# Gathering the rows of seven of eight experts through a DRAM table instead of by one-hot products

## Chip, cores and metric

The kernel runs on one core of a Trainium2 chip. The metric is the device time of one execution in microseconds (us); lower is better. TensorE multiplies matrices, VectorE (DVE), ScalarE (ACT) and GpSimd (POOL) work on rows, SyncE (SP) issues most DMAs, and sixteen DMA engines move data between DRAM and the on-chip memory SBUF. TensorE writes into eight PSUM banks, from which the other engines drain.

## The reference, cut to what matters

256 tokens of 1024 columns go through two layers. The last part of the second layer is a mixture of experts: each token is sent to its two best of eight experts, each a SwiGLU of inner width 3584, in fp32.

```python
def moe_swiglu(h, w_router, w_gate, w_up, w_down):     # h is the normalized x
    logits = xt @ w_router
    top_logit, top_idx = lax.top_k(logits, 2)
    gates = jax.nn.softmax(top_logit, axis=-1)
    ...
    def expert_block(args):
        tok, e = args
        xb = xt[tok]                                   # the rows of the tokens sent to e
        return (jax.nn.silu(xb @ w_gate[e]) * (xb @ w_up[e])) @ w_down[e]
    ...
    y = segment_sum(y_rows[pos] * gates[:, None], flat_tok)
```

The layers before it (pooling, two kinds of attention, a matrix memory, a dense SwiGLU) are not touched.

## The kernel before

**Experts as items.** Expert e is item e, with 96 slots (`SLOTS`, three groups of 32). The rank of a token within an expert (a prefix sum on TensorE, `rank`) is its slot. The on-chip tensor `xg_all` holds, for each item, the transposed rows of its tokens: 128 partitions x 8 chunks k of the 1024 columns x 96 slots. Extra items for experts with over 96 tokens exist in the code; they are skipped when no expert has more.

**How xg_all is made.** VectorE writes one-hot masks `sel_all` (token x slot, for four experts at a time, 384 columns). For each chunk k TensorE multiplies the normalized rows, split into a high and a low fp32r part (`hn_h` by ScalarE, `hn_l` by VectorE in `scaled_low`), with the mask: `gather(half, k)`, four instructions of 384 columns each, `half` 0 for the first four experts and 1 for the others. ScalarE and VectorE drain each product into `xg_all`, times the norm's gain (`gathered_rows`). Products of half 0 run two chunks ahead of the first item's first eight weight pieces, those of half 1 follow the pieces one by one.

**The weights.** SyncE streams every expert's weights through a ring in SBUF of 14 places of 1 MB. An item has 46 pieces in this order: gate part 0 (8), up part 0 (8), gate part 1 (8), up part 1 (8), down (14). A gate or up piece of part 0 is 1 MB, one of part 1 is 0.75 MB, a down piece 1 MB. A place is loaded again once TensorE is through with the piece in it (`wait_expert_used`, L678).

**Inside an item.** `expert_gate_up` (L1377) multiplies 32 slots of `xg_all` with a quarter of a piece, for three groups and four quarters of TensorE; gate products go to banks 0 to 2, up products to banks 3 to 5, of both parts, so part 1 needs them drained of part 0 (`open_bank`). ScalarE takes the SiLU of the gate banks (`gate_silu`). VectorE's `gated(part, item)` multiplies it with the up banks, which drains them (L2445), and transposes the result in blocks of 32x32 (L2449). `expert_down` (L1398) multiplies it with the down pieces. The rows that come out for the first seven experts are stored by ScalarE's DMA queue to a DRAM table `y_d` in slot order; at the end POOL gathers every token's two rows from it with four indirect DMAs (`found`, L1896), each of 128 rows of 4 KB. The last expert is combined by one-hot products.

**The order around the change.** Each engine runs its own list of instructions in order. VectorE, after the rank: masks and low parts, drains, the gates (L2385 to L2396), the tables for extra items (L2401 to L2426), the normalized rows with gain `hn` (L2431, needed for extra items only), `find_rows` (L2504 to L2515, where each token's rows will lie in `y_d`), then `expert_item` 0, 1, and so on. POOL, after the masks of the second layer's mixer: the final norm's gain (`load_gain(4)`), a wait for `find_rows`, a wait for the stored rows, the gather.

Of the kernel before, what the change touches and what calls it, by code (L numbers as in the profile page):

```python
# [34 lines left out]
P = 128  # L35
# [23 lines left out]
NO_ROW = STORED * SLOTS  # L59
# [36 lines left out]
C_SLOTNO = C_EID + 8  # L96
C_QSUM = C_SLOTNO + 16
# [18 lines left out]
def constants():  # L116
# [13 lines left out]
    c[:, C_SLOTNO:C_SLOTNO + NEXTRA] = np.arange(NEXTRA)  # L130
    c[:, C_QSUM:C_QSUM + FOX_H] = np.arange(P)[:, None] % GRP == np.arange(FOX_H)
# [142 lines left out]
FIRST_ITEMS = NE // 2  # L274
GATHERED = FIRST_ITEMS * SLOTS
FIRST_ROWS = [rows for k in range(0, DK + 2, 2) for rows in ((0, k), (1, k - 2), (1, k - 1)) if 0 <= rows[1] < DK]


def plan_banks():
# [74 lines left out]
    for k in range(DK):  # L354
        banks.fill(("gather", 0, k), NG + k % NG)
    for k in range(DK):
        banks.fill(("gather", 1, k), 6 + k % 2)
# [11 lines left out]
def build_trunk(nc, x_d, w, cst_d, out_d, y_d):  # L369
    uses, bank_fills_per_item, bank_signals_per_item = plan_banks()  # L370

    with ExitStack() as ctx:
# [19 lines left out]
        y_stored, y_gathered, rows_found = sem("y_stored"), sem("y_gathered"), sem("rows_found")  # L392

# [17 lines left out]
        def open_bank(pe, use, item=0):  # L411

            b, n, _ = uses[use]
            if n > 1:
# [43 lines left out]
        sel_all = nc.alloc_sbuf_tensor_at("sel_all", [P, T, NE * SLOTS], F32R,  # L458
                                          offset=arena_at + (NE + 1) * DK * SLOTS * 4)
        expert_rows = nc.alloc_sbuf_tensor_at("expert_rows", [P, 2 * DK * SEQ], F32, offset=ht_at)  # L460
        hn_h = ht_h[:, :, :].rearrange("p (t k) c -> p t (k c)", t=T)
        hn_l = ht_l[:, :, :].rearrange("p (t k) c -> p t (k c)", t=T)
# [50 lines left out]
        assert taken[0] <= ARENA and T * NE * SLOTS <= NG * D_FF // P * GRP  # L513
# [11 lines left out]
        found_row = nc.alloc_sbuf_tensor_at("found_row", [P, T * TOP], I32, offset=s_cols_at + 4 * (S_COLS - 8))  # L525
        found_gate = s_cols[:, S_COLS - 4:S_COLS].rearrange("p (c t) -> p c t", t=T)
# [12 lines left out]
        assert taken[0] <= S_COLS - 8  # L539
# [33 lines left out]
        hn_split = sem("hn_split")  # L573
        all_sel_ready = sem("all_sel_ready")
# [295 lines left out]
        def _(pe):  # L870
# [493 lines left out]
            def expert_gate_up(j, item):  # L1364
# [5 lines left out]
                rows = xg_all[:, item, :, :] if item < NE else xg  # L1370
                pe.wait_ge(*expert_landed(j, item))
                for r in range(NG):
# [3 lines left out]
                    for q in range(NQ):  # L1376
                        ins = mm(ps(use)[q * GRP:(q + 1) * GRP, 0:width], rows[:, k, r * GRP:(r + 1) * GRP],  # L1377
                                 weights[:, q, :, :], start=k == 0, stop=k == DK - 1)
# [35 lines left out]
            def gather(half, k):  # L1414

                use = ("gather", half, k)
                open_bank(pe, use)
                for t in range(T):
                    if k == 0:
                        pe.wait_ge(all_sel_ready, T * half + t + 1)  # L1420
                    if (half, k) == (0, 0):
                        pe.wait_ge(hn_split, t + 1)
                    if (half, k, t) == (0, DK // 2, 0):
                        pe.wait_ge(hn_split, 3)
# [25 lines left out]
            def expert_item(item, first=False):  # L1450

                for j, key in enumerate(EXPERT_ORDER):
                    kind, part, k = key
                    if first and j < DK:
                        if k + 2 < DK:
                            gather(0, k + 2)
                        pe.wait_ge(*drained(("gather", 0, k)))
# [8 lines left out]
                    if first and j < DK:  # L1466
                        gather(1, j)
# [24 lines left out]
            for k in range(2):  # L1492
                gather(0, k)
            expert_item(0, True)
            for k in range(DK):
# [21 lines left out]
        def _(act):  # L1517
# [238 lines left out]
            def scaled_high(t, cols):  # L1756

                fn(hn_h[:, t, cols], x[:, t, cols], ACT.Copy, scale=rstd[:, 3, t:t + 1]).then_inc(hn_high, 1)
# [11 lines left out]
            scaled_high(0, slice(0, DM))  # L1770
# [9 lines left out]
            for half in range(2):  # L1780
                scaled_high(1, slice(half * 512, half * 512 + 512))
# [4 lines left out]
            def gathered_rows(half, k):  # L1786

                use = ("gather", half, k)
                act.wait_ge(*filled(use))
                fn(xg_all[:, half * FIRST_ITEMS:(half + 1) * FIRST_ITEMS, k, :],  # L1790
                   ps(use)[:, 0:GATHERED].rearrange("p (i s) -> p i s", i=FIRST_ITEMS), ACT.Copy,
                   scale=vec[:, V_GAIN + k:V_GAIN + k + 1]).then_inc(drain_sem(use), 1)
# [10 lines left out]
            def expert_item(item, first=False):  # L1803
                if first:
                    for half, k in FIRST_ROWS:
                        gathered_rows(half, k)
                gate_silu(0, item)
                gate_silu(1, item)
                if 0 < item <= STORED:
                    act.wait_ge(y_stored, 16 * (1 + NQ * item))  # L1810
# [778 lines left out]
```

## Time and profile before

| | us |
|---|---|
| median of three runs | 1409.15 |
| lowest and highest | 1407.79, 1412.46 |
| the profiled execution | 1407.62 |
| span of its trace | 1405.4 |
| TensorE busy in the span | 1376.2 (98%) |
| VectorE, ScalarE, POOL busy | 407.5, 328.8, 34.3 |

The trace is of one execution. The span runs from the first to the last instruction; the execution's own time is 2.2 us longer. An engine counts as busy while an instruction runs on it; an instruction that waits is not busy. The chain that ended last is followed back from the last instruction, at each step to what released it. "Landing" is the time from a DMA's issue to its completion. The expert stage runs from about 510 us to the end.

### The profile page before, as it was taken

What the parts mean: (1) busy time and instruction counts of PE and PEld (TensorE: products, weight loads), DVE (VectorE), ACT (ScalarE), POOL (GpSimd) and SP (SyncE); (2) the same over time, 40 slices, a digit from 0 to 9 for tenths busy, and PEclk for the clock granted to TensorE, in tenths of its full rate; (3) what the DMA queues carried; (4) which work ended last, traced back from release to release, by engine and by line L of the source; (5) the groups of instructions that cost most, each with busy time, mean ns of one, the idle gap of its engine ahead of it and who ended that gap; (6) DMA issues with size and microseconds to landing.
All of it is one profiled execution on the core that took longest, in us unless ns stands there. A gap on an engine that the chain in (4) does not pass through costs nothing.

```text
span 1405.4 us, 32521 instructions
## 1 busy us (share of the span) xinstructions
PE 1376.2 (98%) x14787; PEld 818.2 (58%) x14787; DVE 407.5 (29%) x669; ACT 328.8 (23%) x528; POOL 34.3 (2%) x46
## 2 busy tenths in 40 slices
PE   6999999999999999999999999999999999999997
PEld 6987888888898963363353353353354354354344
DVE  5656665565686842100100100100100100100202
ACT  5645544544566731000000000000000000000001
POOL 2000000000012200000000000000000000000000
PEclk9999999999999999999999999999999999999998
DMA  9734555555444379999999999999999999999990
GB/s 298 257 120 145 197 183 181 196 192 180 141 145 150 131 298 338 394 418 414 404 417 415 404 414 417 408 411 417 405 412 418 405 412 416 407 412 414 415 381 32
DMA packets 136766, 443.23 MB, mean 315 GB/s; under 512 B 11210, under 2 KB 67376, under 8 KB 120240
## 3 DMA queue, kind: packets, MB, share of 16 engines
q1 hardware_dynamic: 131824, 433.26, 79.7%
q0 software_dynamic: 1648, 5.08, 1.1%
q10 hardware_dynamic: 3152, 2.76, 0.6%
q8 instruction: 118, 1.93, 0.6%
q14 instruction: 24, 0.20, 0.0%
HBM read 437.26 MB, written 3.81 MB: 314 GB/s over the span
## 4 chain that ended last, share of the span: by engine, by line
PE 94%; DVE 3%; DMA 1%; ACT 1%; issue 1%; SPq 0%; POOL 0%; DVEq 0%
PE bank L1377 41%; PE bank L1398 21%; PE bank L1142 7%; PE bank L892 6%; PE bank L894 5%; PE bank L893 5%; PE bank L1143 4%; DMA raw<-in_ev_w_in 1%; PE bank L1145 1%; PE bank L1426 1%; DVE arena L2174 0%; PE bank L1014 0%; PE bank L1060 0%; DVE low L690 0%; POOL arena L1875 0%
## 5 line engine op out<-in xcount | busy, mean ns | idle before, releaser
L1377 PE MATMUL bank<-ring,arena 128*32 128x512 f32 (+1 forms) x6144 | 580.6, 539 | 0.0
L1377 PEld LDWEIGHTS bank<-ring,arena 128*32 128x32 f32 x6144 | 198.7, 110 | 372.7 <-issue 371.4
L1398 PE MATMUL bank<-ring,arena 128*32 128x256 f32 x5376 | 291.5, 379 | 0.0
L1398 PEld LDWEIGHTS bank<-ring,arena 128*32 128x32 f32 x5376 | 174.7, 110 | 117.1 <-issue 3.1
L2445 DVE TENSOR_TENSOR expert_rows<-expert_rows,bank 128x512 f32<-128x512 f32 (+1 forms) x48 | 29.8, 621 | 694.7 <-PE bank L1377 503.2
L690 DVE TENSOR_TENSOR low<-raw,high 128x2048 fp32r<-128x2048 f32 x73 | 167.3, 2294 | 83.8 <-ACT high L685 83.7
L685 ACT ACTIVATE high<-raw 128x2048 fp32r<-128x2048 f32 x73 | 139.3, 1910 | 54.0 <-PE bank L894 44.1
L1142 PE MATMUL bank<-ht_both,high 128*128 128x512 f32 x392 | 140.5, 397 | 0.6 <-DVE ht_both L1933 0.6
L1801 ACT ACTIVATE expert_rows<-bank 128x512 f32<-128x512 f32 (+1 forms) x48 | 25.9, 544 | 407.1 <-PE bank L1377 407.0
L1143 PE MATMUL bank<-ht_both,low 128*128 128x256 f32 x448 | 116.5, 281 | 0.0
L1815 ACT ACTIVATE y_f<-bank 128x256 f32<-128x256 f32 x21 | 8.1, 384 | 353.4 <-PE bank L1398 353.4
L1143 PEld LDWEIGHTS bank<-ht_both,low 128*128 128x128 f32 x448 | 84.5, 189 | 5.2
L1142 PEld LDWEIGHTS bank<-ht_both,high 128*128 128x128 f32 x392 | 73.7, 188 | 16.2 <-issue 0.8
L892 PE MATMUL bank<-ht_both,high 128*128 128x256 f32 x224 | 65.1, 291 | 2.4 <-DVE ht_both L1933 2.0
L894 PE MATMUL bank<-ht_both,low 128*128 128x256 f32 x224 | 63.9, 285 | 0.0
L893 PE MATMUL bank<-ht_both,high 128*128 128x256 f32 x224 | 63.9, 285 | 0.0
L892 PE MATMUL bank<-high,ht_both 128*128 128x256 f32 x160 | 46.2, 289 | 0.1
L892 PEld LDWEIGHTS bank<-ht_both,high 128*128 128x128 f32 x224 | 43.5, 194 | 3.4 <-DVE ht_both L1933 2.3
L893 PE MATMUL bank<-low,ht_both 128*128 128x256 f32 x160 | 45.3, 283 | 0.0
L894 PE MATMUL bank<-high,ht_both 128*128 128x256 f32 x160 | 45.2, 283 | 0.0
L892 PE MATMUL bank<-high,f_act_h 128*128 128x512 f32 x112 | 44.2, 395 | 0.0
L894 PE MATMUL bank<-high,f_act_l 128*128 128x512 f32 x112 | 43.9, 392 | 0.0
(328 smaller groups left out, 1063.6 us busy)
## 6 DMA issues: line engine op xcount, KB each, us to landing
ring<-in_moe_w_down SPq DMA_DIRECT2D x112, 1024.0 KB, 8.4
ring<-in_moe_w_gate SPq DMA_DIRECT2D x64, 1024.0 KB, 8.5
ring<-in_moe_w_up SPq DMA_DIRECT2D x64, 1024.0 KB, 8.6
ring<-in_moe_w_gate SPq DMA_DIRECT2D x64, 768.0 KB, 7.8
ring<-in_moe_w_up SPq DMA_DIRECT2D x64, 768.0 KB, 7.7
raw<-in_ffn_w_gate SPq DMA_DIRECT2D x14, 1024.0 KB, 4.9
raw<-in_ffn_w_up SPq DMA_DIRECT2D x14, 1024.0 KB, 5.0
raw<-in_ffn_w_down SPq DMA_DIRECT2D x14, 1024.0 KB, 4.9
```

Of the source, the lines that this page charges most:

```text
L685: nc.scalar.activation(high[:, n % SPLITS, :], raw[:, raw_slot(n), :], ACT.Copy).then_inc(high_ready, 1)
L690: nc.vector.tensor_tensor(low[:, n % SPLITS, :], raw[:, raw_slot(n), :], high[:, n % SPLITS, :].bitcast(F32), ALU.subtract).then_inc(split ...
L892: mm(out, l_high, r_high, start=start, stop=False)
L893: mm(out, l_high, r_low, start=False, stop=False)
L894: return mm(out, l_low, r_high, start=False, stop=stop)
L1142: mm(both, wh[:, k, cols], ht_pairs[:, :, k, :], start=k == 0, stop=False)
L1143: mm(both[:, 0, :], wl[:, k, cols], ht_h[:, k, :], start=False, stop=False)
L1145: last = mm(both, wh[:, k, cols], ht_pairs[:, :, k, :], start=False, stop=True)
L1377: ins = mm(ps(use)[q * GRP:(q + 1) * GRP, 0:width], rows[:, k, r * GRP:(r + 1) * GRP], weights[:, q, :, :], start=k == 0, stop=k == DK - 1)
L1398: ins = mm(ps(use)[q * GRP:(q + 1) * GRP, 0:DN], m_act_t[:, r, first + c, :], ring[:, at + c * DM + q * DN:at + c * DM + (q + 1) * DN], st ...
L1801: fn(m_silu[:, r, 0:WIDTHS[part]], ps(use)[:, 0:WIDTHS[part]], ACT.Silu).then_inc(drain_sem(use), 1)
L2445: V.tensor_tensor(m_act[:, r, 0:width], m_silu[:, r, 0:width], ps(use)[:, 0:width], ALU.mult).then_inc(drain_sem(use), 1)
```

## The change

Only the first expert's rows are still gathered by one-hot products, in plain fp32 with a mask of 96 columns. The other seven experts' rows take another way:

- Early, behind the second gain load, POOL clears a new DRAM table `rows_d` (768 rows of 4 KB, and 256 more that take the tokens with no place) and the last part of `y_d`.
- VectorE writes `hn` ahead of the expert stage in a permuted column order, and `find_rows` also works out the place of each token's two copies in `rows_d`.
- POOL scatters the tokens' rows by four indirect DMAs of 128 rows of 4 KB, each waited for before the next.
- For each of items 1 to 7 POOL loads the 96 rows into `rows_in` (the place of `xg`) with four DMAs; the load of an item waits until VectorE has turned the item before it.
- VectorE turns them with one 32x32-block transpose of 128x768 (`turn_rows`), for item i + 1 at the head of item i. In item 0 it then writes `hn` once more in plain order (`plain_rows`).
- TensorE waits for `rows_turned` ahead of items 1 to 7 and reads the turned layout.

The core of the diff:

```diff
-            def gather(half, k):
+            def gather_first(i):
...
-                    for part in (hn_h, hn_l):
-                        last = mm(ps(use)[:, 0:GATHERED], part[:, t, k * P:(k + 1) * P],
-                                  sel_all[:, t, half * GATHERED:(half + 1) * GATHERED],
-                                  start=t == 0 and part is hn_h, stop=t == T - 1 and part is hn_l)
+                for k in (2 * i, 2 * i + 1):
+                    for t in range(T):
...
+                        last = mm(ps(use)[:, k % 2 * SLOTS:(k % 2 + 1) * SLOTS], hn_plain[:, t, k * P:(k + 1) * P],
+                                  sel[:, t, :], start=t == 0, stop=t == T - 1)
                 last.then_inc(fill_sem(use), 1)
...
-            for k in range(2):
-                gather(0, k)
+            for i in range(PAIRS):
+                gather_first(i)
             expert_item(0, True)
-            for k in range(DK):
-                pe.wait_ge(*drained(("gather", 1, k)))
             for item in range(1, NE):
+                pe.wait_ge(rows_turned, item)
                 expert_item(item)
...
             load_gain(2, w["norm_mix_g"][1])
+            pool.wait_ge(cst_loaded, 16)
+            zeros = cst[:, C_CM:C_CM + P]
+            pool.dma_start(rows_d[0:NO_ROW, :].rearrange("(p b) (a c) -> p (b a) c", p=P, c=P),
+                           zeros[:, None, :].to_broadcast([P, DK * SLOTS * NE // P, P])).then_inc(rows_cleared, 16)
...
-            load_gain(4, w["norm_final_g"])
             pool.wait_ge(rows_found, 1)
-            pool.wait_ge(y_stored, 16 * (1 + NQ * STORED))
+            pool.wait_ge(rows_cleared, 16 * 3)
+            pool.wait_ge(hn_ready, 2 * T * 3 + NQ * T)
+            for n in range(T * TOP):
+                pool.indirect_dma_start(rows_d[:, :], bass.IndirectOffsetOnAxis(ap=row_place[:, n:n + 1], axis=0),
+                                        hn[:, n % T, :], None, bounds_check=NO_ROW + SEQ - 1, oob_is_err=True).then_inc(
+                                            rows_scattered, 16)
+                pool.wait_ge(rows_scattered, 16 * (n + 1))
+            for item in range(1, NE):
+                if item > 1:
+                    pool.wait_ge(rows_turned, item - 1)
+                src = rows_d[item * SLOTS:(item + 1) * SLOTS, :].rearrange("(r i) c -> i r c", i=GRP)
+                for q in range(NQ):
+                    pool.dma_start(rows_in[q * GRP:(q + 1) * GRP, :].rearrange("p (r c) -> p r c", r=NG),
+                                   src[:, :, q * DN:(q + 1) * DN]).then_inc(rows_loaded, 16)
+            load_gain(6, w["norm_final_g"])
+            pool.wait_ge(y_stored, 16 * NQ * STORED)
...
-            one_hot_first(0, 0)
-            scaled_low(1, slice(0, 512), 2)
-            one_hot_first(0, 1)
-            scaled_low(1, slice(512, DM), 3)
-            gathered_rows(1)
             for t in range(T):
-                one_hot_first(1, t)
+                one_hot_first(t)
+            for i in range(0, PAIRS, 2):
+                gathered_rows(i)
...
-            for k in range(3, DK, 2):
-                gathered_rows(k)
...
+            def turn_rows(item):
+
+                dve.wait_ge(rows_loaded, 16 * NQ * item)
+                V.transpose(xg_all[:, item, :, :].rearrange("p k s -> p (k s)"), rows_in[:, :]).then_inc(rows_turned, 1)
+
+            def plain_rows():
+
+                for t in range(T):
+                    for half in range(2):
+                        cols = slice(half * 512, half * 512 + 512)
+                        V.scalar_tensor_tensor(hn[:, t, cols], x[:, t, cols], rstd[:, 3, t:t + 1], g_row[:, cols],
+                                               ALU.mult, ALU.mult).then_inc(hn_ready, 1)
+
             def expert_item(item, first=False):
+                if isinstance(item, int) and item + 1 < NE:
+                    turn_rows(item + 1)
+                if first:
+                    plain_rows()
                 if item > STORED:
                     add_contributions(item - 1)
...
+                    steps.done(V.scalar_tensor_tensor(spare, sums, 0.0, cst[:, C_TOKEN:C_TOKEN + T], ALU.is_ge, ALU.mult))
+                    steps.done(V.scalar_tensor_tensor(row_place[:, choice], sums, float(NO_ROW), spare, ALU.add, ALU.add))
```

## Rows read from the trace of the kernel before

**Rows 1.** The page's slices: the span in 40 equal parts, tenths busy, and GB/s.

```profile
PE   6999999999999999999999999999999999999997
...
DMA  9734555555444379999999999999999999999990
GB/s 298 257 120 145 197 183 181 196 192 180 141 145 150 131 298 338 394 418 414 404 417 415 404 414 417 408 411 417 405 412 418 405 412 416 407 412 414 415 381 32
```

**Rows 2.** The chain that ended last, in order of time: start, length, what.

```profile
511.08 2.01 PE bank L1426 x10
513.09 2.71 PE bank L1377 x24
...
545.47 51.70 PE bank L1377 x576
597.17 36.26 PE bank L1398 x672
633.43 72.16 PE bank L1377 x768
```

**Rows 3.** SyncE's waits, 540 to 1400 us: total us, times, longest.

```profile
SPq L678 <- PE bank L1377: 391.3, 186, 3.4
```

**Rows 4.** Landings of ring loads issued from 700 to 810, then 1300 to 1380 us.

```profile
DMA to landing us min/median/max: 6.3/8.2/9.0
...
DMA to landing us min/median/max: 11.3/12.9/13.8
```

**Rows 5.** TensorE in order of time, around 507 us: start, length, instructions (x).

```profile
506.15 1.81 PE L1354 MATMUL bank<-cst 128*128 128x128 f32 x14
...
508.87 0.59 PE L1361 MATMUL bank<-s_cols,cst 128*128 128x8 f32 x4
```

**Rows 6.** VectorE in order of time, 509 to 545 us.

```profile
509.12 0.18 DVE L2373 TENSOR_TENSOR s_cols<-bank,s_cols 128x16 f32<-128x16 f32 x1 [0.56 <-PE bank L1359]
...
513.90 0.17 DVE L2385 TENSOR_TENSOR s_cols<-s_cols 128x16 f32<-128x16 f32 x1
...
515.64 0.16 DVE L2396 COPY s_cols<-bank 128x8 f32<-128x8 f32 x1
...
535.21 0.16 DVE L2401 TENSOR_SCALAR s_cols<-s_cols 128x8 f32<-128x8 f32 x1
...
539.59 0.15 DVE L2426 CAST route_i<-s_cols 1x7 int32<-1x7 f32 x1
...
542.31 0.15 DVE L2504 TENSOR_SCALAR s_cols<-s_cols 128x14 f32<-128x14 f32 x1
...
544.53 0.17 DVE L2515 COPY unread<-s_cols 128x2 f32<-128x2 f32 x1
```

**Rows 7.** VectorE in order of time, at the kernel's end.

```profile
1395.73 3.23 DVE L2463 SCALAR_TENSOR_TENSOR x<-bank,s_cols,x 128x256 f32<-128x256 f32 x8 [1.88 <-PE bank L1445]
```

**Rows 8.** The gather of stored rows, four indirect DMAs: issue to landing.

```profile
DMA to landing us min/median/max: 8.2/11.5/14.9
```

**Rows 9.** POOL in order of time.

```profile
374.22 0.10 POOL L1879 MEMSET arena<- 128x8 f32 x1 [247.14 <-PE bank L894]
...
1298.76 1.09 POOL L1896 DMA_INDIRECT found<-expert_rows_out,found_row  x1 [755.50 <-DMA expert_rows_out<-y_f]
1300.15 1.01 POOL L1896 DMA_INDIRECT found<-expert_rows_out,found_row  x1 [0.30 <-issue]
```

**Rows 10.** DMA issues from 480 us: times, KB each, median us to landing.

```profile
g_row<-in_norm_final_g POOLq DMA_DIRECT2D x1, 512.0 KB, 5.8
```

**Rows 11.** Issues of the expert rows' stores: duration in ns, first and last start.

```profile
L1823 ACTq DMA_DIRECT2D expert_rows_out<-y_f x28: 310/452/1637, 634.1 to 1286.8; - x28
```

**Rows 12.** VectorE's groups by shape, 540 to 1390 us: busy us, mean ns.

```profile
L2445 DVE TENSOR_TENSOR expert_rows<-expert_rows,bank 128x512 f32<-128x512 f32 x24 | 16.5, 688 | 480.9 <-PE bank L1377 480.9
L2449 DVE STREAM_TRANSPOSE arena<-expert_rows 128x512 f32<-128x512 f32 x24 | 15.1, 681 | 0.0
...
L2449 DVE STREAM_TRANSPOSE arena<-expert_rows 128x384 f32<-128x384 f32 x24 | 11.9, 548 | 0.0
...
L2431 DVE SCALAR_TENSOR_TENSOR hn<-x,rstd,g_row 128x512 f32<-128x512 f32 x4 | 2.7, 733 | 0.0
```

**Rows 13.** Busy time by engine in the dense layer, granted clock, DMA share, GB/s.

```profile
142.00:200.00 58.00, 58.00 (x317) 49.95 (x316) 36.47 (x44) 29.53 (x43) 0.00 (x0) 1.00 0.55 183
```

**Rows 14.** TensorE's waits, 126 to 361 us: total us, times, longest.

```profile
PE bank L1142 <- DVE ht_both L1933: 0.6, 1, 0.6
```

More of the change, by code:

```diff
@@ L96 @@
 C_SLOTNO = C_EID + 8
+C_TOKEN = C_SLOTNO + 8
 C_QSUM = C_SLOTNO + 16
@@ L273 @@
 DOWN_BANKS = {0: 6, 1: 7, 2: 2}
-FIRST_ITEMS = NE // 2
-GATHERED = FIRST_ITEMS * SLOTS
-FIRST_ROWS = [rows for k in range(0, DK + 2, 2) for rows in ((0, k), (1, k - 2), (1, k - 1)) if 0 <= rows[1] < DK]
+PAIRS = DK // 2
+assert NEXTRA <= C_TOKEN - C_SLOTNO and T <= C_QSUM - C_TOKEN
 def plan_banks():
@@ L353, in plan_banks @@
     banks.fill("counts", 7)
-    for k in range(DK):
-        banks.fill(("gather", 0, k), NG + k % NG)
-    for k in range(DK):
-        banks.fill(("gather", 1, k), 6 + k % 2)
+    for i in range(PAIRS):
+        banks.fill(("gather", i), NG + i)
     before = list(banks.count), list(banks.signals)
@@ L1369, in expert_gate_up @@
                 weights = ring[:, at:at + NQ * width].rearrange("p (b q i) -> p q b i", q=NQ, i=GRP)
-                rows = xg_all[:, item, :, :] if item < NE else xg
+                turned = xg_all[:, item, :, :].rearrange("p k s -> p (k s)") if 0 < item < NE else None
+                rows = xg_all[:, 0, :, :] if isinstance(item, int) and item == 0 else xg
                 pe.wait_ge(*expert_landed(j, item))
@@ L1453, in expert_item @@
                     kind, part, k = key
[L1454 to L1457, printed above, removed]
+                    if first and j < DK and k % 2 == 0:
+                        pe.wait_ge(*drained(("gather", k // 2)))
                     if kind == "d":
@@ L1769, in _ @@
             rstd_of_router(0)
-            scaled_high(0, slice(0, DM))
+            scaled_rows(0, slice(0, DM))
             squares_of_router(1, 0)
@@ L1780, in _ @@
             for half in range(2):
-                scaled_high(1, slice(half * 512, half * 512 + 512))
+                scaled_rows(1, slice(half * 512, half * 512 + 512))
             fn(unread[:, :], inv_ms[:, 3, :], ACT.Exp)
@@ L1804, in expert_item @@
                 if first:
-                    for half, k in FIRST_ROWS:
-                        gathered_rows(half, k)
+                    for i in range(1, PAIRS, 2):
+                        gathered_rows(i)
                 gate_silu(0, item)
@@ L2428, in _, with quadrant @@
             for t in range(T):
-                for half in range(2):
-                    cols = slice(half * 512, half * 512 + 512)
-                    V.scalar_tensor_tensor(hn[:, t, cols], x[:, t, cols], rstd[:, 3, t:t + 1], g_row[:, cols], ALU.mult,
+                for q in range(NQ):
+                    def quadrant(row):
+                        return row.rearrange("p (k q i) -> p k q i", k=DK, q=NQ)[:, :, q, :]
+                    V.scalar_tensor_tensor(hn[:, t, q * DN:(q + 1) * DN].rearrange("p (k i) -> p k i", k=DK),
+                                           quadrant(x[:, t, :]), rstd[:, 3, t:t + 1], quadrant(g_row[:, :]), ALU.mult,
                                            ALU.mult).then_inc(hn_ready, 1)
```

123 lines of the change are left out of this document (61 added, 62 removed).

## The prediction

> **What bounds the kernel now.** I read the page's slices first. TensorE is busy in nearly every slice, and from slice 15 on the DMA engines are too [rows 1]; either could be the limit of the expert stage, so the slices do not decide. The chain that ended last decides: from 545.47 us to the end of the eighth expert it is TensorE alone, and item 0's down product follows its gate and up product without a gap [rows 2]. SyncE confirms it: in the expert stage it waits again and again, 391 us in all, for the gate and up products to give back a place of the weight ring [rows 3]. The weights are therefore ahead. How far: the ring holds 14 pieces of 1 MB, an item uses 42 such units in 72.16 + 36.26 = 108.4 us (the second item's, equal to the others), and a freed place is needed again 13 units later, 33.6 us. A piece lands 8.2 us after its issue in mid-stage and 12.9 us after the late gather of stored rows [rows 4]. So TensorE sets the time of all eight items, and any TensorE work ahead of or between the pieces shows in the total, until some other wait reaches it.
>
> The row to look at is the start of the stage [rows 2]: between 513.09 and 545.47 us the first eight pieces take 8 x 2.71 = 21.7 us, and the rest, 10.7 us, is one-hot products pushed between them; another 2.0 us of them stand ahead of the first piece.
>
> **What is removed.** The one-hot products of all eight experts (64 instructions of 384 columns), their four wide one-hot masks and the split of the normalized rows into high and low parts. What takes their place is 16 products of 96 columns, each of two passes, 32 instructions, all ahead of the first piece. TensorE's nearest rows with full weights are 14 instructions in 1.81 us (0.129 us each) and 4 in 0.59 us (0.148) [rows 5]; 32 cost 4.1 to 4.7 us, and I take 4.1. They can start when the rank is drained (509.30) and two masks of 128x96 are made: under half of a 128x512 operation, some 0.2 us each, so 509.7. The first piece starts at 509.7 + 4.1 = 513.8. The drains of the four groups hide behind the later groups and the first pieces (ScalarE and VectorE take two each); only if one took over 2 us would it show. If the first eight pieces had run without interruption to 545.47, they would have begun at 523.8; so the removal is worth 523.8 - 513.8 = **10.0 us**, provided that nothing stops TensorE afterwards. The weights do not: pieces 14 and later are issued as places come free, and the ring had its 33.6 us of lead.
>
> **What is added: a chain of DMAs and one queue behind it.** VectorE must now, in item 0, turn the rows of expert two before it gates item 0's first part: the wait on the loaded rows stands ahead of the four plain-row operations and of the gating. Queued behind this wait is the drain of the first part's up banks, and TensorE waits for that drain when it opens the up banks of the second part. Before, that point came at 545.47 + 8 x 2.71 + 8 x 1.88 = 582.2 us (1.88 is what remains of 51.70 us over 16 pieces of the second part); the gating was long over. It now comes at 572.2. When is the drain ready?
>
> VectorE: the third product group ends near 512.9, its drain of 0.4 us at 513.3. The gates' chain, first to last instruction, took 1.9 us, the route tables 4.5 us, finding the rows 2.4 us [rows 6]. The rows with gain are now eight operations of 128x256, 0.40 us each by eight of that size in 3.23 us [rows 7]; finding the rows has four more small dependent steps of about 0.2 us. Sum: 513.3 + 1.9 + 4.5 + 3.2 + 3.2 = 526.1 us, when the scatter may start.
>
> Scatters: four, each with a wait for its landing behind it on POOL, so none overlaps another. No scatter was in the kernel before. Nearest is the gather of stored rows, the same 128 rows of 4 KB in an indirect DMA from POOL, while weights stream: 8.2 us for the shortest, 11.5 and 14.9 for those queued behind others [rows 8]; POOL's gap between two of them is 0.3 us [rows 9]. Below it stands a plain 512 KB load from POOL, 5.8 us [rows 10]. I take 8.2 + 0.3 = 8.5, since nothing is queued ahead of a serial one: 34 us, ending at 560.1. Bounds: 4 x 5.8 = 23.2 and 4 x 11.5 = 46 us.
>
> Row loads of expert two: four DMAs of 96 KB in 1 KB runs. The mirror is the store of an expert's rows, four DMAs of the same size: the last was issued at 1286.8 and POOL, which waited for it, went on at 1298.8 [rows 9, 11], 12 us. The lower bound is the 5.8 us of the plain load plus three issues, 7.4 us. I take 10, nearer the store, whose runs are as short: 570.1.
>
> VectorE after that: one transpose of 768 columns (548 ns at 384 and 681 at 512 give 0.95 us), four plain-row operations, 2.7 us, and the first gating, 0.69 us [rows 12]: 4.4 us, so the first up bank is free at 574.5. TensorE wanted it at 572.2: a **stall of 2.3 us**, the new wait. All later experts' rows are loaded an item ahead, 100 us early, and their 0.95 us transposes fall where VectorE is idle, so I cost them at nothing.
>
> **The sum** is -10.0 + 2.3 = -7.7 us against the profiled execution's 1407.62 us: 1399.9. That execution was at the low end of the runs; against their median, 1409.15, the forecast is **1401.5 us**.
>
> **Costed at nothing.** The clearing of the two DRAM tables, 3.5 MB, is issued by POOL after the second gain load at 126.5 us. POOL has nothing to do from there for 247 us [rows 9]; its transfer runs beside the dense layer's weights, where the DMA engines are busy 55% and TensorE waited 0.6 us in 235 us [rows 13, 14]. Without that cover it would cost up to 3.5 MB at 412 GB/s, 8.5 us. The extra traffic of the expert stage, 2.1 MB scattered and seven loads of 0.39 MB, is 4.85 MB or 11.8 us of DMA time at that rate. The 2.1 MB of the late gather raised the landing from 8.2 to 12.9 us and it stayed there, so the engines have almost no spare rate to win a backlog back. Without any recovery the landing would end near 12.9 + 11.8 = 24.7 us, still under 33.6. The final gain's load moves behind all row loads, to about the sixth item, and is wanted only after the last item.
>
> **Rivals.** (a) No stall: scatters at 5.8 us end at 549.3, loads at 556.7 to 560, the drain is ready by 564 against 572.2. Then the full 10.0 us is gained: 1399.2. For it speaks that the margin is only 2.3 us; against it, that the gather's own shortest landing was 8.2 us. The Trainium skill, "DMA: Bandwidth & Descriptors", section "Anatomy of one DMA — SWDGE (gpsimd) path", gives about 2.0 us plus bytes over 436 GB/s for a DMA from POOL, an estimate of 3.2 us per scatter, which would mean this case; the trace has 8.2 us for the same bytes, so it disagrees.
> (b) The chain is longer, by 3.5 us or more: scatters at 9.5 us and loads at 12 give a drain at 580.5, a stall of 8.3 and a gain of only 1.7: 1407.5. For it: a write to DRAM was not measured with its landing, and every microsecond of a scatter counts four times.
> (c) Slower: the scatter takes the median of the queued gathers, 11.5 us. 526.1 + 46 + 12 + 4.4 = 588.5, a stall of 16.3 us, 6.3 us slower: 1415.5. It decides from 8.5 + 7.7 / 4 = 10.4 us per scatter on. Against it: that median includes waiting behind the gathers before.
> (d) The change does not reach the bound because the DMA engines become it: TensorE waits on weights after the extra 11.8 us of traffic. It decides once the lead of 33.6 us is used up, 8.9 us beyond my worst landing; with no lead at all, all 11.8 us would show: -7.7 + 11.8 = 4.1 us slower, 1413.3.
>
> **Chances.** Forecast (stall under 5.8 us) 0.42; (a) 0.20; (b) 0.24; (c) 0.08; (d) and clearing on the path 0.06. A change of 0.3%, 4.2 us, is about what a measurement here can tell from none. Faster by more: forecast and (a), 0.62. Within: (b), 0.24. Slower: (c) and (d), 0.14. The range runs from the full gain with a little of its spread, 1398.5, to a chain 9 us longer than mine (a stall of about 11 us), 1410.5. The likeliest alone: 1399 to 1405.
>
> **What would show it.** After: no product of 384 columns between the first eight pieces, and the first piece near 513.8 us; four scatters one after the other, 8 to 9 us apart, from about 526 us; one TensorE wait on VectorE before the second part's up product of item 0, about 2 us long, and none in the other seven items of 108.4 us; ring landings below 25 us. I am wrong if the scatters' spacing is over 10 us, if TensorE waits on ring DMAs, or if the first piece starts after 516 us.

## The result, and the profile after

The kernel after takes 1405.0 us (median of 13 runs, 1404.21 to 1407.45) against 1409.37 us for the kernel before in the same sets (13 runs): a ratio of 0.9974, 95% interval 0.9967 to 0.9982. The forecast was 1401.5 us. The gain is real, but it is 4.4 us by the medians and 3.7 us by the ratio, about half of the 7.7 us that were forecast. The profiled execution took 1404.95 us, with a span of 1403.2 us (before: 1407.62 and 1405.4), so the two traces differ by only 2.2 us.

The start of the expert stage, TensorE in order of time (start, length, line, instructions, and in brackets the idle time before it), answers to [rows 2]:

```profile
509.87 3.78 PE L1430 MATMUL bank<-arena,expert_rows 128*128 128x96 f32 x32 [0.24 <-issue]
513.59 56.89 PE L1382 MATMUL bank<-ring,arena 128*32 128x512 f32 x576
577.94 17.30 PE L1382 MATMUL bank<-ring,arena 128*32 128x384 f32 x192 [7.47 <-DVE expert_rows L2452]
595.05 36.45 PE L1403 MATMUL bank<-ring,arena 128*32 128x256 f32 x672
```

The first weight piece starts at 513.59 us, and no one-hot products stand between the pieces any more; the first expert's are the row of 32 ahead of them. After 56.89 us TensorE stands still for 7.47 us, until VectorE has drained the first part's up banks (L2452). The down product, which began at 597.17 in [rows 2], begins at 595.05 here (595.24 in the chain below).

The chain that ended last, in order of time (start, length, what), shows what VectorE was late for:

```profile
525.38 0.18 DVE unread L2541
525.62 0.81 issue
526.43 8.65 DMA expert_rows_in<-hn,row_place
535.13 0.73 issue
535.86 9.45 DMA expert_rows_in<-hn,row_place
545.37 0.72 issue
546.09 8.13 DMA expert_rows_in<-hn,row_place
554.27 0.72 issue
554.99 8.71 DMA expert_rows_in<-hn,row_place
563.70 0.29 issue
563.99 1.74 POOL arena L1910 x3
565.73 7.84 DMA arena<-expert_rows_in
...
574.50 2.70 DVE hn L2491 x4
577.20 0.61 DVE expert_rows L2452
577.80 0.14 issue
577.94 17.30 PE bank L1382 x192
595.24 36.26 PE bank L1403 x672
```

Four scatters, one behind the landing of the other, lead without a gap to the row load, VectorE and TensorE. The same rows give the terms of the sum.

Two more views matter. Busy time by engine in stretches of the trace (us, then busy and count for TensorE, its weight loads, VectorE, ScalarE, POOL; then the granted clock, the DMA share and GB/s):

```profile
572.00:574.00 2.00, 0.00 (x0) 0.00 (x0) 0.40 (x1) 0.00 (x0) 0.00 (x0) 1.00 1.02 390
575.00:577.00 2.00, 0.00 (x0) 0.00 (x0) 2.00 (x4) 0.00 (x0) 2.00 (x4) 0.50 1.04 414
577.00:579.00 2.00, 1.06 (x8) 0.46 (x12) 2.00 (x5) 0.98 (x2) 0.03 (x1) 0.50 1.03 408
579.00:581.00 2.00, 2.00 (x16) 0.67 (x12) 1.80 (x3) 0.49 (x1) 0.00 (x0) 0.50 1.03 264
...
700.00:710.00 10.00, 10.00 (x172) 5.48 (x168) 3.93 (x7) 0.00 (x0) 2.15 (x4) 1.00 1.03 408
710.00:715.00 5.00, 5.00 (x100) 3.12 (x96) 0.00 (x0) 0.00 (x0) 0.00 (x0) 1.00 1.04 306
715.00:725.00 10.00, 10.00 (x192) 6.22 (x188) 0.00 (x0) 0.00 (x0) 0.00 (x0) 1.00 1.02 417
```

The first four rows are the stall and the first 3 us after it: TensorE had stood idle from 570.5 us on, its clock fell to 0.50, the lower of its two levels (1.2 GHz), and was still there when the work came back at 577.9. The last three rows are the load of one expert's rows, from 710 to 715 us. While it runs the DMA engines are just as busy (share 1.04), yet they move 306 GB/s instead of 408 to 417.

The landings of ring loads issued from 700 to 810, from 1250 to 1300 and from 1300 to 1380 us answer to [rows 4]:

```profile
DMA to landing us min/median/max: 14.6/16.3/19.0
...
DMA to landing us min/median/max: 18.8/26.0/31.0
...
DMA to landing us min/median/max: 18.1/21.7/30.1
```

Before, the median was 8.2 us in mid-stage. Now it is 16.3 us there and 26.0 us late in the stage, where the gather of stored rows comes on top (POOL issues it from 1296.80 us on). The longest is 31.0 us, just under the 33.6 us at which, by the prediction's count, a late piece would stop TensorE, and TensorE has no wait on the ring in this kernel.

### The profile page after: what moved, and what is told of

Read it like the earlier page. It is cut to its first block, busy times and chain, and to the rows that moved or that the text cites. A ratio compares the mean times of both kernels' runs of the same rounds, so it can differ in the third digit from the quotient of the medians.

```text
span 1403.2 us, 32489 instructions
## 1 busy us (share of the span) xinstructions
PE 1367.4 (97%) x14755; PEld 822.5 (59%) x14755; DVE 411.1 (29%) x681; ACT 323.5 (23%) x520; POOL 57.2 (4%) x81
## 4 chain that ended last, share of the span: by engine, by line
PE 89%; DMA 4%; DVE 4%; issue 1%; ACT 1%; SPq 0%; POOL 0%; DVEq 0%; POOLq 0%
PE bank L1382 37%; PE bank L1403 21%; PE bank L1142 7%; PE bank L892 6%; PE bank L894 5%; PE bank L893 5%; PE bank L1143 4%; DMA expert_rows_in<-hn,row_place 2%; DMA raw<-in_ev_w_in 1%; PE bank L1145 1%; DMA arena<-expert_rows_in 1%; DVE arena L2193 0%; PE bank L1014 0%; PE bank L1060 0%; DVE low L690 0%
## 5 line engine op out<-in xcount | busy, mean ns | idle before, releaser
L1382 PEld LDWEIGHTS bank<-ring,arena 128*32 128x32 f32 x6144 | 205.1, 110 | 379.0 <-issue 377.2
L1403 PEld LDWEIGHTS bank<-ring,arena 128*32 128x32 f32 x5376 | 179.6, 110 | 112.2 <-issue 3.0
L2452 DVE TENSOR_TENSOR expert_rows<-expert_rows,bank 128x512 f32<-128x512 f32 (+1 forms) x48 | 29.4, 621 | 655.6 <-PE bank L1382 477.7
```

Source lines behind the costliest of these rows:

```text
L1382: ins = mm(ps(use)[q * GRP:(q + 1) * GRP, 0:width], rows_of_group, weights[:, q, :, :], start=k == 0, stop=k == DK - 1)
L1403: ins = mm(ps(use)[q * GRP:(q + 1) * GRP, 0:DN], m_act_t[:, r, first + c, :], ring[:, at + c * DM + q * DN:at + c * DM + (q + 1) * DN], st ...
L2452: V.tensor_tensor(m_act[:, r, 0:width], m_silu[:, r, 0:width], ps(use)[:, 0:width], ALU.mult).then_inc(drain_sem(use), 1)
```

## The experiments

Each time stands with its ratio to the kernel before, measured beside it, and the 95% interval of that ratio. A ring wait is a wait of TensorE for a piece of weights that has not landed.

**Is the stall the whole loss?** Theory A: no, the weights' lead runs out once the stall is gone. Theory B: yes, and without it the whole gain appears. e1 moves VectorE's wait for the rows behind the gating:

```diff
             def expert_item(item, first=False):
-                if isinstance(item, int) and item + 1 < NE:
-                    turn_rows(item + 1)
-                if first:
-                    plain_rows()
...
                 gated(0, item)
+                if isinstance(item, int) and item + 1 < NE:
+                    turn_rows(item + 1)
+                if first:
+                    plain_rows()
```

> VectorE gates the first part of an item before it turns the next item's rows (and before the plain rows in item 0); no work is left out. Both theories: TensorE's wait of 7.5 us in item 0 goes, and with it the half-speed clock behind it (1.8 us), so TensorE's own path is 9.3 us shorter. Theory A (the DMA engines have no lead left: the longest ring landing was 31.0 us of the 33.6 us that a place has): the weights are then late by most of it near the end, TensorE waits on ring loads in the last items, and the time falls by only 2 to 4 us, to about 1402. Theory B (the weights keep up anyway): no wait on the ring, the whole 9.3 us, about 1395.7.

Measured: 1403.25 us (0.9960, 0.9946 to 0.9974). The stall and the low clock are gone. TensorE in e1 in order of time, as above:

```profile
513.63 72.37 PE L1382 MATMUL bank<-ring,arena 128*32 128x512 f32 x768
585.81 36.44 PE L1403 MATMUL bank<-ring,arena 128*32 128x256 f32 x672
```

Item 0 reaches its down product 9.2 us earlier than in the kernel after (585.81 against 595.05), but the total falls by 1.8 us only, and the two ratios' intervals overlap. TensorE's waits in e1's expert stage (total us, times, longest):

```profile
PE bank L1382 <- DMA ring<-in_moe_w_up: 4.1, 5, 1.0
PE bank L1403 <- DMA ring<-in_moe_w_down: 1.0, 1, 1.0
```

And the landing of its ring loads issued from 1250 to 1300 us:

```profile
DMA to landing us min/median/max: 18.0/28.0/37.3
```

37.3 us is beyond 33.6, and TensorE now waits for weights. Theory A holds, B's 1395.7 us doesn't. The waits shown are 5.1 us of the 7.4 us that e1 loses again behind item 0; the loading of weights into TensorE, which runs beside the products, waits for the ring too (23.3 us in all, in part hidden), so the rest probably stands there. The 33.6 us hold in every trace of this document: where no ring load issued from 560 to 1300 us took more than 31.2 us to land, there is no ring wait; where one took 33.6 us or more, there is.

e2 moves only the four plain-row operations behind the gating (`plain_rows` alone in the edit of e1).

> Only the four plain-row operations of item 0 move behind the gating of its first part; no work is left out. The wait of TensorE shrinks by their 2.7 us, from 7.5 to 4.8 us. Theory A: the time falls by about that, since 2.6 us of the weights' lead are left; if the clock does not drop after the shorter wait, by up to 1.8 us more on TensorE's path, which the weights then eat. Theory B: 2.7 to 4.5 us.

Measured: 1403.14 us (0.9959, 0.9943 to 0.9975). The stall falls from 7.5 to 3.8 us, TensorE waits 1.0 us on the ring, and the time is that of e1: how much of the stall is removed makes no difference beyond a point. The up product behind the shorter stall took 17.32 us, as long as in the kernel after, so the clock fell here too. e3 leaves out two of the four scatters, so the rows of the second choice are missing:

```diff
-            for n in range(T * TOP):
+            for n in range(T):
                 pool.indirect_dma_start(rows_d[:, :], ...
```

> Two of the four scatters are left out, so the rows of the tokens' second choices stay zero. The chain to the first row load is some 19 us shorter, so TensorE does not wait in item 0 at all. Theory A: the path is 9.3 us shorter and 1 MB of traffic (2.5 us) is gone: TensorE waits on the ring near the end by about 4 us and the time is about 1400. Theory B: no wait on the ring, 1395.7.

Measured: 1401.34 us (0.9945, 0.9930 to 0.9961). No stall, 3.3 us of ring waits. e4 adds to e1 that only expert two's rows are loaded; the other experts reuse that load, so 24 of 28 loads are left out.

```diff
-            for item in range(1, NE):
+            for item in range(1, 2):
```

> As the first of these four, but only expert two's rows are loaded and turned for all seven items, so the other experts work on wrong rows; 24 of 28 row loads are left out. Theory A: the six loads took some 13 us of lead (the lead fell from about 19 to 7 us over items 1 to 5), so the weights now stay ahead and the whole 9.3 us show: about 1395.7. Theory B: the same time as the first of these four, which is then 1395.7 too.

Measured: 1396.46 us (0.9905, 0.9889 to 0.9920), no wait on the ring, landings of 25.8 us at most from 1250 to 1300 us. So the full gain is there as soon as the row loads stop. The six loads that are left out have 5.7 us of bytes (0.39 MB each, 0.95 us at 412 GB/s); they held back 6.8 us, after they had used up the lead that the ring had. From the first weight piece, which starts at 516.08 us in e4's trace and at 513.63 in e1's, to the end of the trace it is 7.6 us (880.2 against 887.8). Whether their bytes or the way they are loaded does it, e4 does not tell; e9 below moves all the bytes.

**Why does a row load cost more than its bytes?** Theory N: its destination of 32 partitions. e5 takes e1 and loads with three DMAs over 128 partitions:

```diff
-                for q in range(NQ):
-                    pool.dma_start(rows_in[q * GRP:(q + 1) * GRP, :].rearrange("p (r c) -> p r c", r=NG),
-                                   src[:, :, q * DN:(q + 1) * DN])
+                for r in range(NG):
+                    pool.dma_start(rows_in[:, r * DN:(r + 1) * DN],
+                                   src[r * GRP:(r + 1) * GRP, :].rearrange("i (q c) -> q i c", q=NQ))
```

> The turn stands behind the gating as in the first experiment, and an item's rows are loaded by three DMAs over all 128 partitions instead of four DMAs over 32 partitions each; same bytes, no work left out. In the trace of the changed kernel the DMA engines moved 306 GB/s in the 5 us of a row load, against 408 before and 417 after it. Theory N (the loads into 32 partitions at a time slow every queue): the wide loads cost only their bytes, 0.95 us of lead each instead of 2 to 3.8, the lead stays, TensorE waits on the ring for at most 1 us and the time is 1396 to 1397.5. Rival M (any load by POOL's queue costs that much): as the first experiment, 1403.

Measured: 1415.49 us (1.0038, 1.0025 to 1.0052), slower than before, with 12.1 us of ring waits. Taken alone this speaks against N; but e5 changes a second thing, the order of the dimensions (below). e8 puts the same loads into the order of the kernel after.

> The changed kernel's order, with the three wide loads per item only; no work left out. The stall of TensorE in item 0 shrinks by what the first load gains, from 9.6 us to 7 or 8: a stall near 5.5 us and a time of 1402 to 1403.5 by theory N, no wait on the ring, and ring landings that stay under 25 us to the end (31.0 in the changed kernel). By rival M the stall is the same or shorter and the landings grow as before.

Measured: 1413.9 us (1.0031, 1.0018 to 1.0043): a stall of 11.0 us and 3.8 us of ring waits, so the wide loads are also longer in themselves. e6 takes e1 and issues the four narrow loads from ScalarE's queue instead of POOL's:

```diff
+            def load_rows(item):
+                src = rows_d[item * SLOTS:(item + 1) * SLOTS, :].rearrange("(r i) c -> i r c", i=GRP)
+                for q in range(NQ):
+                    act.dma_start(rows_in[q * GRP:(q + 1) * GRP, :]...
```

> As the first experiment, with the same four narrow row loads per item, but issued on ScalarE's queue instead of POOL's; no work left out. Theory N: the loads are as narrow as before, so the lead still runs out: about 1403, with the DMA engines near 300 GB/s during a load. Rival M (it is POOL's queue): the lead stays, 1396.5.

Measured: 1401.95 us (0.9946, 0.9933 to 0.9960), 352 GB/s from 578 to 585 us, where a load runs, 3.9 us of ring waits. POOL's queue is not the cause, at most a small part (1.3 us less than e1). e7 asks about the chain alone: the order of the kernel after, all four scatters issued and then waited for once, with a spare row for each choice.

```diff
-                pool.wait_ge(rows_scattered, 16 * (n + 1))
+            pool.wait_ge(rows_scattered, 16 * T * TOP)
```

> The order of the changed kernel, but the four scatters are issued one behind the other and waited for once (the tokens with no place get a row of their own for each choice); no work left out. The gather of four stored parts, issued so, took about 19 us from the first issue to the last landing; the four scatters in series took 37.6. So the chain is some 18 us shorter and TensorE does not wait for VectorE in item 0. By theory A the time is that of the first experiment, about 1403, with waits on the ring; if a scatter's time is transfer and not waiting, the stall stays and so does 1405.

Measured: 1404.56 us (0.9957, 0.9942 to 0.9973). The loads are issued at 548.16 us instead of 563.99, the stall is gone, and 5.4 us of ring waits are there instead, as theory A has it.

Seven kernels then separate the causes; each is e1 with another load, and all of them put wrong rows into the experts, as the load alone is asked about.

e9 reads 3 KB without a gap into each of 128 partitions, in one DMA; e10 the same in four DMAs of 32 neighbouring partitions; e11 has the load of e1 from the input `x` instead of the table.

```diff
+                pool.dma_start(rows_in[:, :], src.rearrange("(p r) c -> p (r c)", r=NG))           # e9
+                    pool.dma_start(rows_in[q * GRP:(q + 1) * GRP, :], src[q])                      # e10, q = 0 to 3
+                src = x_d[0, (item % 2) * SLOTS:(item % 2 + 1) * SLOTS, :].rearrange(...)          # e11
```

> With VectorE's turn behind the gating, as in e1, an item's rows are loaded by one DMA of 128 partitions, each of which reads 3 KB of the table without a gap (the values then stand in the wrong places; the bytes are the same). What is asked: why the DMA engines fall from 421 to some 310 GB/s while rows are loaded, also for the weights' packets. Theory S, the 1 KB pieces read from rows 4 KB apart: the rate stays over 390 GB/s, the lead of the weights lasts, TensorE waits nowhere for the ring, about 1396.5 us. Theory D, destinations in 32 partitions at a time: about 1396.5 us here too, the next kernel tells. Theory T, the table as such (where it lies in DRAM): the rate falls as in e1, about 1403.3 us.

> As e9, but by four DMAs into 32 partitions each, as in the kernel after; each partition reads 3 KB of the table without a gap, so that only the source is changed against e1 (values in the wrong places). Theory S (pieces of 1 KB apart from each other): over 390 GB/s during a load and about 1396.5 us. Theory D (32 partitions at a time) and theory T (the table as such): some 310 GB/s and about 1403.3 us.

> As e1 in every shape and wait, but the rows of items two to eight are read from the input tensor x instead of the table (same pieces, same strides; wrong values). Theory T (the table as such): over 390 GB/s during a load and about 1396.5 us. Theories S and D: some 310 GB/s and about 1403.3 us, as e1.

Measured: e9 1395.71 us (0.9901, 0.9884 to 0.9919), no ring wait; e10 1405.24 us (0.9961, 0.9946 to 0.9976); e11 1403.08 us (0.9951, 0.9934 to 0.9968). Not the table (e11 is as e1), and not the 1 KB pieces alone (e10 has 3 KB). Nor is it the bytes: e9 moves the same bytes as e1. The next four:

```diff
-                    pool.dma_start(rows_in[q * GRP:(q + 1) * GRP, :], src[q])     # e13: pieces 12 KB apart
+                    pool.dma_start(rows_in[q:P:NQ, :], src[q])                    # e16: the same sources
...
+                pool.dma_start(rows_in[:, :], src.unsqueeze(0).to_broadcast([NQ, GRP, NG * DN]))  # e14
+                src = rows_d[...].rearrange("(i r) c -> r i c", r=NG)            # e15, loads of e5
```

> As e10 (four DMAs into 32 neighbouring partitions each, 3 KB without a gap per partition, values in the wrong places), but the 32 pieces of a DMA are read 12 KB apart, so that each DMA reads over all 384 KB of the item's rows instead of one quarter of them. Theory R (the engines slow when they all read from one small stretch of DRAM at a time): over 390 GB/s during a load and about 1396 us. Theory D (32 neighbouring partitions written at a time) and theory C (the number of DMAs): some 270 to 310 GB/s as e10 and about 1404 us.

> As e13, with the same four sources, but each DMA writes every fourth partition, so that it reaches over all 128 (values in the wrong places). Only the destination differs from e13, and only the number of DMAs (four instead of one) from e9. Theory D: over 390 GB/s and about 1396 us. Theory C: as e10, about 1404 us. Theory R: about 1396 us here as in e13.

> As e9 (one DMA into 128 partitions, 3 KB without a gap per partition), but the four blocks of 32 partitions all read the same first quarter of the item's rows, 96 KB (wrong values; the bytes moved are the same). Theory R: the rate falls as in e10, about 1404 us. Theories D and C: over 390 GB/s, about 1396 us as e9.

> As e5 (three DMAs into 128 partitions each, pieces of 1 KB, 1415.5 us), but the 32 rows of a DMA are every third row of the item, so that each DMA reads over 384 KB instead of 128 KB (values in the wrong places). Theory R: over 390 GB/s during a load and about 1396 us. Theories D and C, for which e5 was slow for another cause (the pieces of 1 KB, or three DMAs): as e5, about 1415 us.

Measured: e13 1404.51 us (0.9968, 0.9957 to 0.9978); e16 1398.21 us (0.9921, 0.9904 to 0.9937); e14 1425.61 us (1.0122, 1.0100 to 1.0143); e15 1414.94 us (1.0047, 1.0032 to 1.0063). e14's time is beyond what any theory had.

In the traces the expert stage begins at different times (513.1 to 516.4 us), though these edits lie behind that point. From the first weight piece to the end of the trace, which leaves this out, the kernels fall into three groups: 880.2 to 880.3 us in e4, e9 and e16; 887.5 to 887.9 in e1, e7, e10, e11 and e13; 898.3 to 909.7 in e5, e8, e14 and e15. The kernel after has 889.6.

e13 and e16 differ in one thing, which partitions a DMA writes. The stretch from 673 to 677 us, where both load the rows of item 3, columns as above, in e13:

```profile
673.00:677.00 4.00, 4.00 (x56) 1.61 (x52) 0.00 (x0) 0.00 (x0) 0.00 (x0) 1.00 1.05 290
```

and in e16:

```profile
673.00:677.00 4.00, 4.00 (x56) 1.63 (x52) 0.00 (x0) 0.00 (x0) 0.00 (x0) 1.00 1.02 409
```

290 against 409 GB/s, with the same sources, the same bytes and the same number of DMAs: theory D, 32 neighbouring partitions written at a time. It is the weights that go short: in these 4 us SyncE's queue moved 0.76 MB in e13 and 1.22 MB in e16, POOL's 0.38 and 0.39 MB. TensorE waits 4.8 us on the ring in e13 and nowhere in e16. Spreading the source does nothing (e13 as e10, e15 as e5), so theory R fell, and four DMAs instead of one cost nothing that shows: e16 and e9 both take 880.3 us from the first weight piece on, and the 2.5 us between their medians appear in the traces ahead of it (516.32 against 513.41 us).

The Trainium skill, "SBUF — State Buffer", section "Door 1: The DMA port swizzle", says that a DMA's rate depends on how many of SBUF's 16 ports its partitions reach, and that partitions 0 to 31 reach eight of them; by its formula every fourth partition reaches all 16. The trace agrees: 290 against 409 GB/s. The Trainium skill's table in that section has 189 GB/s measured for partitions 0 to 31, and about 218 as their limit; no run here has such a transfer without the weights beside it.

That leaves e5, e8, e14 and e15, which write 128 partitions and are slower still. What they share is a source whose outermost dimension is four (`q`). The Trainium skill, "DMA: Bandwidth & Descriptors", section "Rules for kernel authors", says that an outermost dimension under 16 confines a DMA to at most that many of the 16 engines. The times fit it (e9 has 128 there), and so do the times of the packets in e14's trace: in each of the six row loads from 567 to 1020 us, at most 4 of the load's 64 packets of 6 KB are under way at once, and it takes 11 to 12 us; in e9 up to 13 to 15 are, and it takes 2 to 3 us. But the traces do not name the engine of a packet, and no run changed that dimension alone: this part is argued, not shown.

**A kernel that does the whole work with e9's load.** The table of e17 holds the rows in quarters: an item's 96 slots of the first 1 KB, then of the second. Slot 3i+r stands in column 32r+i in all masks and stores, so that each partition's three pieces lie side by side. For this each row is scattered in four pieces of 1 KB.

```diff
             for n in range(T * TOP):
-                pool.indirect_dma_start(rows_d[:, :], bass.IndirectOffsetOnAxis(ap=row_place[:, n:n + 1], axis=0),
-                                        hn[:, n % T, :], None, ...
-                pool.wait_ge(rows_scattered, 16 * (n + 1))
+                for q in range(NQ):
+                    pool.indirect_dma_start(rows_d[:, :], bass.IndirectOffsetOnAxis(
+                        ap=row_place[:, n * NQ + q:n * NQ + q + 1], axis=0), hn[:, n % T, q * DN:(q + 1) * DN], None, ...
+            pool.wait_ge(rows_scattered, 16 * NQ * T * TOP)
...
-                src = rows_d[item * SLOTS:(item + 1) * SLOTS, :].rearrange("(r i) c -> i r c", i=GRP)
-                for q in range(NQ):
...
+                src = rows_d[item * NQ * SLOTS:(item + 1) * NQ * SLOTS, :].rearrange("(p r) c -> p (r c)", r=NG)
+                pool.dma_start(rows_in[:, :], src).then_inc(rows_loaded, 16)
...
-    c[:, C_SLOTP:C_SLOTP + NG] = np.arange(P)[:, None] % GRP + GRP * np.arange(NG)
+    c[:, C_SLOTP:C_SLOTP + NG] = NG * (np.arange(P)[:, None] % GRP) + np.arange(NG)
```

> A kernel that does the whole work and whose row load is the one of e9: the table holds the rows in quarters of 1 KB, an item's 96 slots of the first quarter, then of the second and so on, and slot 3i+r stands in column 32r+i everywhere, so that each of the 128 partitions reads 3 KB without a gap in one DMA. For this each row is scattered in four pieces: 16 scatters, issued one behind the other and waited for once; VectorE's turn stands behind the gating as in e1. Theory D (the loads into 32 neighbouring partitions take the weights' lead): over 390 GB/s during a load, no wait for the ring; the scatters at 4.75 us each, as in e7, last 76 us and end at about 604 us, the first load at 609 us, ahead of item 1 at 622 us: 1396 to 1398.5 us. Rivals: the scatters of 1 KB pieces take over 5.6 us each, and TensorE waits for the first turned rows, 16 us of scatters a microsecond each: over 1400 us; or the pieces slow the weights' packets as the loads did, and the lead is gone: about 1403 us.

Measured: 1396.22 us (5 runs, 1395.55 to 1398.07; 0.9904, 0.9890 to 0.9918), faster than both kernels. POOL in order of time: the first two scatters, the last one and the first row load.

```profile
527.79 1.10 POOL L1907 DMA_INDIRECT expert_rows_in<-hn,row_place  x1 [49.51 <-DVE unread L2558]
529.20 1.01 POOL L1907 DMA_INDIRECT expert_rows_in<-hn,row_place  x1 [0.30 <-issue]
...
547.26 0.98 POOL L1907 DMA_INDIRECT expert_rows_in<-hn,row_place  x1 [0.30 <-issue]
553.57 0.58 POOL L1917 DMA_DIRECT2D arena<-expert_rows_in  x1 [5.33 <-DMA expert_rows_in<-hn,row_place]
```

TensorE's item 0, in order of time:

```profile
514.14 72.37 PE L1386 MATMUL bank<-ring,arena 128*32 128x512 f32 x768
586.33 36.44 PE L1407 MATMUL bank<-ring,arena 128*32 128x256 f32 x672
```

A stretch with a row load, columns as above:

```profile
670.00:676.00 6.00, 6.00 (x80) 2.39 (x76) 0.00 (x0) 0.00 (x0) 0.00 (x0) 1.00 1.02 410
```

And the landing of ring loads issued from 1250 to 1300 us:

```profile
DMA to landing us min/median/max: 18.4/26.6/31.1
```

TensorE waits nowhere in the expert stage, the rate stays at 410 GB/s, and landings stay under 33.6 us. From the first weight piece to the end of the trace it takes 880.3 us, as e9 does. The expected 76 us for the scatters was far too long: issued one behind the other, all 16 landed in 25.8 us (527.79 to 553.57), less than the kernel after needs for four that wait for each other (37.6 us).

## Why the prediction was off

The step that failed is the new wait in the sum: 2.3 us were put in for it, and it took 7.5 us and, through the clock, 1.8 us more that the sum had at nothing. The mechanism was the forecast one (TensorE waits for VectorE, which waits for the scatters and the load); its size was not, and 1.2 us more from the removal hid a part of the error by luck.

- **Removal.** The first piece at 513.8 us: 513.59. Worth 10.0 us: 11.2, since an uninterrupted item 0 ends its gate and up products at 513.59 + 72.37 = 585.96 instead of 597.17. The 2.71 us that I took from [rows 2] are those of a piece that stands alone between other products; in an unbroken row, the 24 pieces of the after row and the 32 of e1 give (72.37 - 56.89) / 8 = 1.94 us for a piece of part 1 and 2.59 for one of part 0. So TensorE also wanted the up banks at 570.5 us, not 572.2.
- **Rows found.** 526.1 forecast, 525.56 measured (525.38 + 0.18).
- **Scatters: the largest error within it.** 4 x 8.5 = 34 us to 560.1 was forecast; the loads were issued at 563.99. From one issue to the next it was 9.4, 10.2, 8.9 and 9.0 us (one interval over the 10 us that I had named as a sign of error): 8.1 to 9.45 us in flight and 0.7 us until POOL goes on, plus 0.9 us ahead of the first. The 8.2 us that I took was the shortest gather of [rows 8], and 0.3 us was POOL's gap when it waits for nothing.
- **Loads and VectorE.** 10 and 4.4 us forecast; 9.6 (563.99 to 573.60) and 4.2 us measured. The drain was ready at 577.8 instead of 574.5.
- **The stall.** 2.3 us forecast, 7.5 measured: 3.3 us from the later drain, 1.7 from the earlier demand, the rest in starting again. It came from the difference of two sums of similar size, so an error of a tenth in the scatters (37.6 against 34 us) and one of 1.7 us in the demand trebled it.
- **The clock, not in the forecast.** The up product after the stall took 17.30 instead of 15.48 us, 1.8 us more, as the granted clock was 0.50 at its start. Behind e2's stall of 3.8 us and e8's of 11.0 it took 17.32 and 17.21 us, so the clock cost about as much there. 11.2 - 7.5 - 1.8 = 1.9 us is the gain at the down product of item 0 (595.24 against 597.17), and it is what the two traces differ by at the end, within 0.3 us.
- **The extra traffic.** I costed it by bytes, landings of at most 24.7 us. They reached 31.0. That no ring wait would appear was right for this kernel, by 2.6 us; but the full gain of rival (a), 1399.2 us, was out of reach with these loads: with the stall gone, e1 ends at 1403.25. The price by bytes fails twice. A load into 32 neighbouring partitions holds up the weights' loads (290 against 409 GB/s). And the removal itself probably uses lead, which I did not count, as TensorE asks for the weights earlier: loads of the ring issued from 520 to 530 us, when one scatter had been issued at most, landed in 7.9 us before (median) and in 12.1 after. In e4, with no row load after the first item's, the median from 560 to 1300 us was 19.8 us, against 8.3 before; how much of this is the scatters, no run separates.
- **Rivals.** The course was nearest to (b), a longer chain, up to a stall of 7.5 against its 8.3 us; (c) did not occur, and (d) only once e1 had taken the stall away. (a)'s estimate of 3.2 us per scatter, worked out from the Trainium skill ("DMA: Bandwidth & Descriptors", "Anatomy of one DMA — SWDGE (gpsimd) path"), was rightly not followed for scatters that wait for each other (8.1 to 9.45 us). Items 1 to 6 took 108.4 us each, as forecast, and item 7 109.0.

## What to carry to other kernels

Cost a transfer beside a saturated stream by what it does to the stream: the partitions it writes count, and so does the lead that it takes at each repetition; a row of GB/s during the transfer shows it. Before removing a stall, look what is next in line (here the landing of weights against 33.6 us), since the gain ends there. Where a wait is the difference of two long sums, give its size the error of both sums, and put the wait behind work that doesn't need it.

## What was not expected of the hardware

- Row loads into 32 neighbouring partitions lower the rate of all DMA traffic: 290 GB/s in e13 against 409 in e16, whose DMAs write every fourth of all partitions.
- 16 indirect scatters issued one behind the other landed in 25.8 us, 1.3 us apart at issue; four that each wait for the landing before took 37.6 us.
- TensorE's granted clock was still 1.00 from 572 to 574 us, inside the stall, and 0.50 from 575 to 581, so a stall of 7.5 us cost 9.3. A stall of 3.8 us (e2) cost 1.8 us of clock as well.
